# Five query and key pairs a layer by seven block products, with one of four weight combinations on GpSimd

## The chip, the cores and the metric

One core of a Trainium2 chip runs the whole program in one launch. The metric is the device time of that launch in microseconds (us). TensorE (PE in the profile) multiplies matrices, VectorE (DVE) and ScalarE (ACT) do elementwise work and read the results out of the accumulator banks (`ps`), GpSimd (POOL) does elementwise work and issues some transfers, and SyncE (SP) issues the transfers of the weights.

## The reference

Two blocks run one after the other on 256 tokens of 1024 features, in float32. The first (latent attention, pooling, two mixtures of experts) isn't touched. The second has two layers:

```python
h = rmsnorm(x, g_norm)
z = h @ w_in                 # 1024 x 13312, cut into dq dk dv dg lq lk lv lg mq mg mgate
o_a = diff_attention(dq, dk, dv, lam, bias)      # 8 heads, two score maps each
o_b = the softmax-weighted sum of dilated_group(lq, lk, lv) over three dilations, 4 heads
o_m = memory_attention(mq, mk, mv)               # 4 heads
merged = sigmoid(gates) * (the three, each times silu(its gate), each times its own matrix), added up
x = x + merged @ w_out
```

The change is in `h @ w_in` alone, in the columns that become dq, dk (1024 each) and lq, lk (1536 each).

## The kernel before

**Chunks.** `w_in` is read in 26 chunks of 512 columns (`CW`), 2 MB each, into a ring of four slots (`cslots`, `CRINGS = 4`). SyncE loads the chunk at position `i` of `PLAN` into slot `i % 4` as soon as the last product of position `i - 4` is done (`sp_second`). Chunks 0 to 3 (dq and dk) are loaded by two transfers each, in short runs of columns (`by_maps`, L486), the others by one (L489). `PLAN` gives the order: 4, 5, 6, 7, 0, 1, 2, 3, then 8 to 14 each beside one head of the differential attention (heads 0 to 6), 15, 16 (beside head 7), 17, 20, 21 and so on.

**Chunks taken by feature.** For chunks 0 to 3, 8 to 13 and 18 the result is wanted with features on the partitions. `product` (L607) holds a 128x128 piece of the weights and moves all 256 tokens past it: 32 such products a chunk, in two halves of a bank each, and ScalarE copies each half to `dqk` or `lqk` (L811, L814). Each float32 product is two instructions in the trace, so a chunk is 64.

**Pairs.** Where the result is wanted with tokens on the partitions, two neighbouring chunks are done as one pair by Winograd's scheme: weights and input are cut into 2x2 blocks, and seven block products (`pair_product`, units `u` = 0 to 6, L640) take the place of eight. Four combinations of the input blocks (S1, S2, S3, S4) are made once a layer; four combinations of the weight blocks are made by VectorE in place in the slots, each over 128x2048 numbers (`combine_w(i, j)`, L1089): `j` = 0 makes the weights of unit 3, `j` = 1 of unit 6, `j` = 2 of unit 4, `j` = 3 of unit 5. `j` = 2 overwrites a block that `j` = 1 reads. ScalarE copies out units 0, 1, 3 and 5; VectorE adds units 2, 4 and 6 to a first part (L1095) and adds parts together (L1099). Products take two banks in turn, so a unit waits until the bank of the unit two before it was taken.

**Heads.** Each head is a job laid between the products. On TensorE: `scores` (L557), then products, then `turn` (transposes of the weights of attention, L523), then products, then `values` (L584). On VectorE: `scale_max` (two scalings L1003 and two maxima L989), then `weigh` (from the reciprocal L1023 to the last of the L1031), and `gated` (L1043) once `values` is done. ScalarE does the exponentials and the squares. With a chunk by feature, one head goes with one chunk: scores, 16 products, turn, 16 products, values. In a pair, the first head's `turn` stands behind unit 1 and the second's behind unit 4; VectorE's list in `pair` is one fixed order, each step waiting for the last.

GpSimd's list in the second block (`pool_second`) holds the loads of the attention biases (L1330), two scalings a layer, and the loads of gains.

Of the kernel before, what the change touches and what calls it, by code (L numbers as in the profile page):

```python
# [77 lines left out]
def layer_plan():  # L78
# [13 lines left out]

PLAN = layer_plan()
PAIRS = [i for i, (c, _, _) in enumerate(PLAN)
         if c == ("br_diff", 0) or (c[0] == "w_in" and c[1] in (4, 6, 14, 16, 20, 22, 24))]
HALVES = [4 if c[0] in ("br_dil", "br_mem") or i in PAIRS else 3 if i - 1 in PAIRS else 2
# [16 lines left out]
for _i in PAIRS[2:]:  # L113
    COMBOS += (["diff x"] if _i == DIFF_PAIR else []) + [(_i, j) for j in range(4)]
OUT_COMBOS = ["first w", "second w", "s1", "s2", "s4", "fourth w", "third w", "s3"]
# [60 lines left out]
def build(nc, a, out):  # L176
    ctx = ExitStack()
    with ctx:
# [147 lines left out]
        turned_of = dict(diff=oaT, dil=obT, mem=omT, merged=mergedT)  # L326
        KH, COMBINED, TANHS = KD // 2, len(COMBOS), 20
        S1, S2, S3x = consts[:, P:P + KH * P], gap_rows[:, :], x_comb[:, 0:KH * P]
        S4_of = [arena[:, AW - 3 * P + k * P:AW - 2 * P + k * P] for k in range(3)] + [x_comb[:, KH * P:]]
        first_parts = {i: PT3[:, 0, :] if i == GATE else S3[:, 2, :] for i in PAIRS}  # L330
        S_dil = S3[:, 0:2, :].rearrange("p m k -> p (m k)").rearrange("p (t k) -> p t k", t=TT)
# [24 lines left out]
        def combined_for(l, what):  # L356

            return l * COMBINED + COMBOS.index(what) + 1

        tanh_parts = (S3[:, 0, :], PT3[:, 1, :], PT3[:, 2, :], S3[:, 1, :])  # L360
# [80 lines left out]
        def unit_at(i, u):  # L441

            return AT[i, u] if u < 4 else AT[i + 1, u - 4]

        def pair_outputs(i):

            c = PLAN[i][0][1]
            if c == 4:
                return [dv[:, t, cc * CW:(cc + 1) * CW] for t in range(TT) for cc in range(2)]
            if c == 0:  # L450
                return [merged[:, t, cc * CW:(cc + 1) * CW] for t in range(TT) for cc in range(2)]
            if c == 6:
# [61 lines left out]
        def pe_second(pe):  # L514
# [17 lines left out]
            def scores(l, kind, h, J):  # L532
                last = dict(diff=chunk_of("w_in", 3), dil=chunk_of("w_in", 17), mem=chunk_of("w_in", 18))[kind]
                if h == 0:
                    wait_taken(pe, l, last)
                    if kind == "mem":
                        pe.wait_ge(sem("mkv_in"), l * 32 + 32)
# [57 lines left out]
            def product(l, i, half, k0=0, k1=KD):  # L595
# [6 lines left out]
                w = cslots[s]  # L602
                if by_feature(name, c):
                    for u in range(2):
# [17 lines left out]
            def pair_product(l, i, u):  # L622
# [5 lines left out]
                if u == 1:  # L628
                    pe.wait_ge(sem("combined"), combined_for(l, "diff x" if is_diff(i) else ("x", 0)))
                if u > 2:  # L630
                    pe.wait_ge(sem("combined"), combined_for(l, (i, (0, 2, 3, 1)[u - 3])))
                pe.wait_ge(taken_of(l, n), products(l, n) // 2 + 1)
                (a11, a12, _, a22), (s1, s2, s3, _) = x_blocks(i), x_combined(i)
                for k in range(KH):
                    if i == VALUES and u == 1:
# [117 lines left out]

        def by_feature(name, c):
            return name == "w_in" and (c < 4 or 8 <= c < 14 or c == 18)

        def squares(act, l, t):
# [6 lines left out]
        def act_second(act):  # L764
# [36 lines left out]
            def take(l, i, half):  # L801
# [7 lines left out]
                taken = taken_of(l, n)  # L809
                if c < 4:  # L810
                    nc.scalar.copy(dqk[:, 4 * c + 2 * half:4 * c + 2 * half + 2, :], two).then_inc(taken, 1)  # L811
                elif 8 <= c < 14:
                    f = 4 * (c - 8) + 2 * half
                    nc.scalar.copy(lqk[:, f:f + 2, :], two).then_inc(taken, 1)  # L814
                elif c == 18:
                    nc.scalar.copy(mqT[:, 2 * half:2 * half + 2, :], two).then_inc(taken, 1)
                else:
                    nc.scalar.activation(mgt[:, half, :], bank, ACT.Tanh, scale=0.5).then_inc(sem("tanh_ready"), 1)

            def copy_product(l, i, u, dst):  # L820
                n = unit_at(i, u)
                act.wait_ge(sem("bank_full"), filled(l, n + 1))
                nc.scalar.copy(dst, ps[:, bank_at(l, n), :]).then_inc(taken_of(l, n), 1)  # L823

            def pair_tanh(l, i, j, which):
                c = PLAN[i][0][1]
                act.wait_ge(sem("pair_out"), 4 * (l * (len(PAIRS) - 1) + PAIRS.index(i) - 1) + j + 1)
                part = pair_outputs(i)[which]
# [5 lines left out]
            def take_pair(l, i, job_n):  # L834
# [21 lines left out]
                if job1:  # L856
                    act.wait_ge(sem("o_full2"), l * NJOB + job_n + 2)
                    take_turned([PT3[:, m, :] for m in range(TURNS[job1[0]])])
                if after1:
                    take_after(after1)  # L860
# [80 lines left out]
        def dve_lambda_dots(v, ch):  # L941
# [4 lines left out]
            ch(nc.vector.tensor_reduce(lam_dot.rearrange("p a b -> p (a b)"), lam_prod, X, ALU.add))  # L946
            v.sem_inc(sem("lam_dots"), 1)

        def dve_lambda(v, ch):

            v.wait_ge(sem("lam_exps"), 1)
            ch(nc.vector.tensor_tensor(lam_neg, lam_exp[:, :, 1], lam_exp[:, :, 0], ALU.subtract))
# [28 lines left out]
        def dve_second(v):  # L981
# [3 lines left out]
            for l in range(DEPTH):  # L985
# [95 lines left out]
                def combine_w(i, j):  # L1081
                    wa, wb = cslots[i % CRINGS], cslots[(i + 1) % CRINGS]
                    b11, b21, b12, b22 = (w[:, k0:k0 + KH, :] for w in (wa, wb) for k0 in (0, KH))
                    if j == 0:
                        wait_chunk(v, l, i + 1)
                    if j != 1:
                        v.wait_ge(sem("bank_full"), filled(l, unit_at(i, (0, 0, 1, 2)[j]) + 1))
# [4 lines left out]
                def add_product(i, u, dst):  # L1092
                    n = unit_at(i, u)
                    v.wait_ge(sem("bank_full"), filled(l, n + 1))
                    ch(nc.vector.tensor_tensor(dst, first_parts[i], ps[:, bank_at(l, n), :], ALU.add))  # L1095
                    v.sem_inc(taken_of(l, n), 1)
# [17 lines left out]
                def pair(i, job_n):  # L1114
# [7 lines left out]
                    combine_w(i, 0)  # L1122
                    combine_w(i, 1)
                    if job0 and job0[0] != "diff":
# [192 lines left out]
        def pool_second(pool):  # L1317
# [25 lines left out]
            def load_dil(part):  # L1343
# [804 lines left out]
        def _(act):  # L2148
# [30 lines left out]
            act.wait_ge(sem("lam_dots"), 1)  # L2179
            nc.scalar.activation(lam_exp, lam_dot, ACT.Exp).then_inc(sem("lam_exps"), 1)  # L2180
            for c in range(8):
# [463 lines left out]
```

## Time and profile before

| | |
|---|---|
| median of three runs | 2078.16 us (2077.25 to 2079.62) |
| profiled execution, first to last instruction | 2078.3 us |
| TensorE busy | 1822.0 us, 88% |
| VectorE busy | 756.2 us, 36% |
| ScalarE busy | 385.1 us, 19% |
| GpSimd busy | 127.6 us, 6% |
| TensorE's clock over the span, share of full | 0.956 |

The profiled execution lies inside the range of the three runs; no other time is given for it than its span. Busy shares are means over stages with quite different limits, so what counts for the change is the second block, from about 1130 us on. Busy time of a matmul runs from its first column to its modelled end, and neighbours overlap: the pace of a stream is its length over its count.

### The profile page before, as it was taken

How to read it: one execution, taken by the hardware profiler on the slowest of the kernel's cores; microseconds unless marked ns; L12 is line 12 of the kernel's file. 1: busy time of each engine (PE TensorE's matmuls, PEld its weight loads, DVE VectorE, ACT ScalarE, POOL GpSimd, SP SyncE). 2: the span in 40 equal slices, each digit the busy share in tenths (PEclk: the TensorE clock that was granted, in tenths of full speed). 3: DMA queues.
4: the chain of work that ended last, by engine and by line, in shares of the span. 5: the costliest groups of instructions: out<-in, count | busy, mean ns of one | idle time of the engine just before them, and what ended most of it. 6: DMA issues, size and time to landing. Idle time of an engine off the chain costs nothing.

```text
span 2078.3 us, 35046 instructions
## 1 busy us (share of the span) xinstructions
PE 1822.0 (88%) x15030; PEld 1208.6 (58%) x15030; DVE 756.2 (36%) x1288; ACT 385.1 (19%) x889; POOL 127.6 (6%) x186
## 2 busy tenths in 40 slices
PE   8998776777699877766769999999999999999998
PEld 4756455455557555554554588746554588746553
DVE  5651111111144111111105503473757503474656
ACT  4511011011022101100112112222221112222121
POOL 1200000000000000000001401200221001200000
PEclk9999988988899989889989999999999999999999
DMA  8599999999999999999998863443646563443331
GB/s 334 177 365 415 419 421 420 420 420 420 420 397 378 420 420 421 420 420 420 420 419 311 178 202 129 135 162 122 172 154 210 118 206 127 137 153 130 132 122 61
DMA packets 155639, 588.62 MB, mean 283 GB/s; under 512 B 16468, under 2 KB 34260, under 8 KB 106456
## 3 DMA queue, kind: packets, MB, share of 16 engines
q1 hardware_dynamic: 146936, 567.45, 70.9%
q0 software_dynamic: 8544, 18.89, 3.7%
q8 instruction: 120, 1.97, 0.4%
q14 instruction: 39, 0.32, 0.0%
HBM read 577.90 MB, written 8.39 MB: 282 GB/s over the span
## 4 chain that ended last, share of the span: by engine, by line
PE 62%; DMA 17%; SPq 12%; DVE 6%; issue 2%; ACT 1%; DVEq 0%; ACTq 0%
PE ps L640 17%; DMA ring<-in_moe_w_dram 16%; PE ps L607 15%; SPq L1397 8%; PE ps L1677 5%; SPq L1406 4%; PE ps L1657 3%; PE ps L1712 3%; PE ps L613 2%; PE ps L584 1%; PE ps L1968 1%; PE ps L617 1%; PE ps L523 1%; PE ps L557 1%; PE ps L1732 1%
## 5 line engine op out<-in xcount | busy, mean ns | idle before, releaser
L1677 PE MATMUL ps<-ring,xT 128*32 128x128 f32 x8192 | 302.8, 306 | 177.9 <-DMA ring<-in_moe_w_dram 171.9
L1677 PEld LDWEIGHTS ps<-ring,xT 128*32 128x32 f32 x8192 | 262.9, 121 | 243.7 <-DMA ring<-in_moe_w_dram 186.1
L607 PE MATMUL ps<-xT,ring 128*128 128x256 f32 x1408 | 310.1, 380 | 0.0
L607 PEld LDWEIGHTS ps<-xT,ring 128*128 128x128 f32 x1408 | 265.3, 190 | 39.7 <-issue 4.9
L2394 DVE TENSOR_TENSOR arena<-arena,ps 128x256 f32<-128x256 f32 x32 | 13.5, 421 | 558.3 <-ACT arena L2062 558.3
L1089 DVE TENSOR_TENSOR ring<-ring 128x2048 f32<-128x2048 f32 x64 | 146.7, 2292 | 15.6 <-PE ps L640 6.9
L640 PE MATMUL ps<-ring,xT 128*128 128x512 f32 x336 | 151.1, 594 | 0.5 <-ACT xT L774 0.5
L1712 PE MATMUL ps<-arena 128*32 128x512 f32 x768 | 120.1, 607 | 31.6 <-DVE arena L2394 31.6
L1330 POOL DMA_DIRECT2D ring<-gap_bias x160 | 96.4, 672 | 796.9 <-DMA ring<-in_w_in_dram 475.4
L1657 PE MATMUL ps<-arena,x_tm 128*128 128x128 f32 x1024 | 137.3, 291 | 0.0
L1657 PEld LDWEIGHTS ps<-arena,x_tm 128*128 128x128 f32 x1024 | 128.9, 205 | 10.8 <-issue 10.7
L2054 ACT COPY arena<-ps 128x512 f32<-128x512 f32 x32 | 18.7, 585 | 592.6 <-PE ps L1677 592.6
L2410 DVE TENSOR_TENSOR arena<-ps,arena 128x512 f32<-128x512 f32 x128 | 88.5, 691 | 89.1 <-PE ps L1732 80.5
L1732 PE MATMUL ps<-arena 128*128 128x512 f32 x240 | 111.0, 605 | 0.0
L1712 PE MATMUL ps<-ring,arena 128*32 128x512 f32 x256 | 90.5, 616 | 13.4 <-DVE arena L2394 13.4
L640 PEld LDWEIGHTS ps<-ring,xT 128*128 128x128 f32 x336 | 61.8, 190 | 68.4 <-issue 67.3
L640 PE MATMUL ps<-ring,arena 128*128 128x512 f32 x196 | 87.5, 593 | 0.5 <-DVEq L1079 0.5
L1712 PEld LDWEIGHTS ps<-arena 128*32 128x32 f32 x768 | 30.9, 111 | 80.4 <-issue 58.4
L1003 DVE SCALAR_TENSOR_TENSOR arena<-ps,ring 128x512 f32<-128x512 f32 x48 | 33.2, 691 | 116.8 <-PE ps L557 106.5
L1732 PEld LDWEIGHTS ps<-arena 128*128 128x128 f32 x240 | 43.1, 189 | 49.3 <-issue 49.3
L2402 DVE COPY arena<-ps 128x512 f32<-128x512 f32 x32 | 22.1, 691 | 122.1 <-PE ps L1712 122.1
L823 ACT COPY arena<-ps 128x512 f32<-128x512 f32 x64 | 36.9, 580 | 157.5 <-PE ps L640 157.2
(316 smaller groups left out, 2003.0 us busy)
## 6 DMA issues: line engine op xcount, KB each, us to landing
ring<-in_moe_w_dram SPq DMA_DIRECT2D x287, 1024.0 KB, 26.1
arena<-in_moe_w_dram SPq DMA_DIRECT2D x89, 1024.0 KB, 26.8
ring<-in_w_in_dram SPq DMA_DIRECT2D x44, 2048.0 KB, 8.5
ring<-in_w_in_dram SPq DMA_DIRECT2D x16, 1024.0 KB, 12.1
ring<-in_w_br_diff_dram SPq DMA_DIRECT2D x4, 2048.0 KB, 10.5
ring<-in_w_out_dram SPq DMA_DIRECT2D x4, 2048.0 KB, 8.0
arena<-in_moe_w_dram SPq DMA_DIRECT2D x14, 512.0 KB, 15.6
ring<-in_w_mem_kv_dram SPq DMA_DIRECT2D x3, 2048.0 KB, 18.9
```

Source lines behind the costliest of these rows:

```text
L607: m = nc.tensor.matmul(bank[:, u * T:(u + 1) * T], w[:, k, f * P:(f + 1) * P], xT[:, k, :], start=(k == 0), stop=(k == KD - 1))
L613: m = nc.tensor.matmul(bank, x_[:, k, t * P:(t + 1) * P], w[:, k, cc * CW:(cc + 1) * CW], start=(k == 0), stop=(k == KD // 2 - 1))
L640: m = nc.tensor.matmul(ps[:, bank_at(l, n), :], x_, w, start=(k == 0), stop=(k == KH - 1))
L1089: ch(nc.vector.tensor_tensor(dst, x0, x1, ALU.subtract))
L1330: pool.dma_start(dst, src).then_inc(sem("bias_in"), 16)
L1397: sp.dma_start(w[:, part * n1:(part + 1) * n1], src[layer, e].rearrange("(p k) f -> p (k f)", k=KD)).then_inc(got, 16)
L1406: sp.dma_start(w, a["moe_w2"][layer, e].rearrange("(p k) f -> p (k f)", p=P)).then_inc(got, 16)
L1657: m = nc.tensor.matmul(ps[:, 3 + half, (k % 4) * P:(k % 4 + 1) * P], x_kp[:, t, k, :], Pm[:, g % 2, t * P:(t + 1) * P], start=(t == 0), st ...
L1677: m = nc.tensor.matmul(ps[SL * q:SL * q + SL, g % 2, s * P:(s + 1) * P], xs[:, g % 2, k, s * SL:(s + 1) * SL], w[:, c0:c0 + 2 * P - 1:2], ...
L1712: m = nc.tensor.matmul(ps[SL * s:SL * s + SL, 5 + h, :], hT[:, s, k * SL:(k + 1) * SL], w[:, k * D + h * 512:k * D + h * 512 + 512], start ...
L1732: nc.tensor.matmul(ps[:, COMB[2 * t + h], :], C[:, t * P:(t + 1) * P], Y[:, h * 512:(h + 1) * 512], start=True, stop=True).then_inc(sem("c ...
L2410: nc.vector.tensor_tensor(part, ps[:, bank, :], part, ALU.add).then_inc(sem("acc_done"), 1)
```

## The change

Chunks 0 and 1, 2 and 3, 8 and 9, 10 and 11, 12 and 13 become pairs. Their products keep features on the partitions: a 128x128 piece of the (combined) weights is held and a block of 128 tokens is moved past it, so that a unit is 16 products of 128 columns (32 instructions) and a pair 7 units. In the three pairs beside heads, two heads go with one pair, VectorE makes combinations 0, 2 and 3, and GpSimd makes combination 1 (`third_w`) after combination 0; VectorE's combination 2 and TensorE's unit 6 wait for it. `scores` of head 0 waits until all outputs of pair (2, 3) are added up. Two semaphores of an early step become one.

```diff
 PLAN = layer_plan()
+BY_FEATURE = (0, 2, 8, 10, 12)
+BESIDE_MAPS = (8, 10, 12)
 PAIRS = [i for i, (c, _, _) in enumerate(PLAN)
-         if c == ("br_diff", 0) or (c[0] == "w_in" and c[1] in (4, 6, 14, 16, 20, 22, 24))]
+         if c == ("br_diff", 0) or (c[0] == "w_in" and c[1] in BY_FEATURE + (4, 6, 14, 16, 20, 22, 24))]
...
+        def as_taken(i, bank):
+
+            return bank.rearrange("p (f t) -> p f t", f=CW // P) if by_feature(i) else bank
...
+        def pair_outs(l, i, n):
+
+            return 4 * (l * (len(PAIRS) - 1) + PAIRS.index(i) - 1) + n
+
         def pair_outputs(i):
 
             c = PLAN[i][0][1]
+            if by_feature(i):
+                dst, f0 = (dqk, 4 * c) if c < 4 else (lqk, 4 * (c - 8))
+                return [dst[:, f0 + 4 * cc:f0 + 4 * cc + 4, t * P:(t + 1) * P] for t in range(TT) for cc in range(2)]
...
                     wait_taken(pe, l, last)
+                    if kind == "diff":
+                        pe.wait_ge(sem("pair_out"), pair_outs(l, chunk_of("w_in", 2), 4))
...
-                if by_feature(name, c):
+                if name == "w_in" and c == 18:
...
-                if u > 2:
+                if u == 6 and beside_maps(i):
+                    pe.wait_ge(sem("third_w"), third_ws(l, i))
+                elif u > 2:
                     pe.wait_ge(sem("combined"), combined_for(l, (i, (0, 2, 3, 1)[u - 3])))
                 pe.wait_ge(taken_of(l, n), products(l, n) // 2 + 1)
                 (a11, a12, _, a22), (s1, s2, s3, _) = x_blocks(i), x_combined(i)
+                if by_feature(i):
+                    w = (wa[:, :KH], wb[:, KH:], wa[:, KH:], wa[:, :KH], wb[:, KH:], wa[:, KH:], wb[:, :KH])[u]
+                    for f in range(CW // P):
+                        for k in range(KH):
+                            x_ = S4_of[k] if u == 1 else (a11, None, a12, s1, s2, a22, s3)[u][:, k, :]
+                            m = nc.tensor.matmul(ps[:, bank_at(l, n), f * P:(f + 1) * P], w[:, k, f * P:(f + 1) * P],
+                                                 x_, start=(k == 0), stop=(k == KH - 1))
+                    m.then_inc(sem("bank_full"), 1)
+                    return
...
-                if c < 4:
-                    nc.scalar.copy(dqk[:, 4 * c + 2 * half:4 * c + 2 * half + 2, :], two).then_inc(taken, 1)
-                elif 8 <= c < 14:
-                    f = 4 * (c - 8) + 2 * half
-                    nc.scalar.copy(lqk[:, f:f + 2, :], two).then_inc(taken, 1)
-                elif c == 18:
+                if c == 18:
...
                     act.wait_ge(sem("o_full2"), l * NJOB + job_n + 2)
                     take_turned([PT3[:, m, :] for m in range(TURNS[job1[0]])])
+                if job1 and job1[0] == "diff":
+                    square_head(l, job1[1], job_n + 1)
...
                     if j == 0:
                         wait_chunk(v, l, i + 1)
+                    if j == 2 and beside_maps(i):
+                        v.wait_ge(sem("third_w"), third_ws(l, i))
...
                     combine_w(i, 0)
-                    combine_w(i, 1)
+                    if not beside_maps(i):
+                        combine_w(i, 1)
...
+            def third_w(l, i):
+
+                wb = cslots[(i + 1) % CRINGS]
+                pool.wait_ge(sem("combined"), combined_for(l, (i, 0)))
+                nc.gpsimd.tensor_tensor(wb[:, :KH, :], wb[:, KH:, :], wb[:, :KH, :], ALU.subtract).then_inc(
+                    sem("third_w"), 1)
...
                 load_dil(0)
+                for c in BESIDE_MAPS:
+                    third_w(l, chunk_of("w_in", c))
                 pool.wait_ge(sem("max_ready2"), l * NJOB + DH // 2)
                 load_dil(1)
```

## Rows read from the trace of the kernel before

**Rows 1.** The page: busy tenths of TensorE and its granted clock, 40 slices.

```profile
PE   8998776777699877766769999999999999999998
...
PEclk9999988988899989889989999999999999999999
```

**Rows 2.** Two stretches: busy us per engine, granted clock, DMA share, GB/s.

```profile
1180.50:1235.90 55.40, 55.40 (x257) 48.45 (x255) 3.45 (x5) 5.36 (x9) 0.00 (x0) 1.00 0.80 209
1236.60:1335.00 98.40, 98.40 (x504) 85.25 (x504) 33.02 (x76) 26.34 (x86) 18.63 (x32) 1.00 0.43 139
```

**Rows 3.** Timeline of head 4: start us, us, engine, line, operation.

```profile
1302.22 1.13 PE L557 MATMUL ps<-arena 64*128 64x256 f32 x8
...
1303.90 0.69 DVE L1003 SCALAR_TENSOR_TENSOR arena<-ps,ring 128x512 f32<-128x512 f32 x1 [0.22 <-DVE arena L1043]
...
1306.30 0.69 DVE L989 TENSOR_REDUCE tiny<-arena 128x2 f32<-128x512 f32 x1
...
1307.22 0.17 DVE L1023 RECIPROCAL tiny<-tiny 128x2 f32<-128x2 f32 x1 [0.24 <-DVE tiny L989]
...
1308.74 1.00 DVE L1031 SCALAR_TENSOR_TENSOR arena<-arena,tiny 128x256 f32<-128x256 f32 x2
...
1318.62 1.13 PE L557 MATMUL ps<-arena 64*128 64x256 f32 x8
```

**Rows 4.** Streams of held 128x128 weights: timeline, and the page's weight loads.

```profile
1180.51 55.42 PE L607 MATMUL ps<-xT,ring 128*128 128x256 f32 x256
...
161.53 1.95 PE L1657 MATMUL ps<-arena,x_tm 128*128 128x128 f32 x16
...
L607 PEld LDWEIGHTS ps<-xT,ring 128*128 128x128 f32 x1408 | 265.3, 190 | 39.7 <-issue 4.9
```

**Rows 5.** The two transfers of chunk 1, first layer: issue, and time to landing.

```profile
L486 SPq DMA_DIRECT2D ring<-in_w_in_dram x2: 3957/5407/6857, 1168.2 to 1175.1; - x2
...
DMA to landing us min/median/max: 11.6/12.7/13.7
```

**Rows 6.** Timeline where pair (16, 17) follows pair (14, 15), with head 7.

```profile
1361.65 1.14 PE L557 MATMUL ps<-arena 64*128 64x256 f32 x8
...
1362.60 1.53 DVE L1099 TENSOR_TENSOR arena<-arena 128x512 f32<-128x512 f32 x2
...
1364.35 0.69 DVE L1003 SCALAR_TENSOR_TENSOR arena<-ps,ring 128x512 f32<-128x512 f32 x1 [0.22 <-DVE arena L1099]
...
1369.18 1.00 DVE L1031 SCALAR_TENSOR_TENSOR arena<-arena,tiny 128x256 f32<-128x256 f32 x2
...
1370.30 0.66 PE L523 MATMUL ps<-consts,arena 128*128 128x128 f32 x4 [0.45 <-DVEq L1032]
...
1370.41 2.29 DVE L1089 TENSOR_TENSOR ring<-ring 128x2048 f32<-128x2048 f32 x1 [0.22 <-DVE arena L1031]
```

**Rows 7.** Timeline of VectorE inside pair (14, 15), behind head 6's weights.

```profile
1342.77 7.17 DVE L1089 TENSOR_TENSOR ring<-ring 128x2048 f32<-128x2048 f32 x3 [0.22 <-DVE arena L1031]
...
1350.16 0.69 DVE L1095 TENSOR_TENSOR arena<-arena,ps 128x512 f32<-128x512 f32 x1 [0.22 <-DVE ring L1089]
...
1351.09 2.29 DVE L1089 TENSOR_TENSOR ring<-ring 128x2048 f32<-128x2048 f32 x1 [0.24 <-DVE arena L1095]
...
1353.61 0.62 DVE L1043 SCALAR_TENSOR_TENSOR arena<-ps,arena 128x128 f32<-128x128 f32 x2 [0.23 <-DVE ring L1089]
1354.38 0.69 DVE L1099 TENSOR_TENSOR arena<-arena 128x512 f32<-128x512 f32 x1
```

**Rows 8.** Timeline: GpSimd's one combination of two 128x2048 tensors, first block.

```profile
95.84 4.51 POOL L2589 TENSOR_TENSOR arena<-arena 128x2048 f32<-128x2048 f32 x1 [40.89 <-PE ps L1940]
```

**Rows 9.** First block: TensorE after an idle stretch (timeline), and two such stretches.

```profile
291.75 3.64 PE L1677 MATMUL ps<-ring,xT 128*32 128x128 f32 x64 [5.41 <-DMA ring<-in_moe_w_dram]
...
291.80:296.90 5.10, 5.10 (x71) 4.40 (x72) 0.00 (x0) 0.58 (x1) 0.00 (x0) 0.50 1.02 424
321.50:324.30 2.80, 2.75 (x53) 2.48 (x56) 0.00 (x0) 0.00 (x0) 0.00 (x0) 0.51 1.02 424
```

More of the change, by code:

```diff
@@ L93, with beside_maps @@
 PLAN = layer_plan()
+BY_FEATURE = (0, 2, 8, 10, 12)
+BESIDE_MAPS = (8, 10, 12)
 PAIRS = [i for i, (c, _, _) in enumerate(PLAN)
-         if c == ("br_diff", 0) or (c[0] == "w_in" and c[1] in (4, 6, 14, 16, 20, 22, 24))]
+         if c == ("br_diff", 0) or (c[0] == "w_in" and c[1] in BY_FEATURE + (4, 6, 14, 16, 20, 22, 24))]
+def beside_maps(i):
+    (name, c), _, _ = PLAN[i]
+    return name == "w_in" and c in BESIDE_MAPS
 HALVES = [4 if c[0] in ("br_dil", "br_mem") or i in PAIRS else 3 if i - 1 in PAIRS else 2
@@ L113 @@
 for _i in PAIRS[2:]:
-    COMBOS += (["diff x"] if _i == DIFF_PAIR else []) + [(_i, j) for j in range(4)]
+    COMBOS += (["diff x"] if _i == DIFF_PAIR else []) + [(_i, j) for j in range(4) if j != 1 or not beside_maps(_i)]
 OUT_COMBOS = ["first w", "second w", "s1", "s2", "s4", "fourth w", "third w", "s3"]
@@ L327, in build, with by_feature @@
         KH, COMBINED, TANHS = KD // 2, len(COMBOS), 20
+        def by_feature(i):
+            (name, c), _, _ = PLAN[i]
+            return name == "w_in" and c in BY_FEATURE
+        def as_taken(i, bank):
+            return bank.rearrange("p (f t) -> p f t", f=CW // P) if by_feature(i) else bank
         S1, S2, S3x = consts[:, P:P + KH * P], gap_rows[:, :], x_comb[:, 0:KH * P]
         S4_of = [arena[:, AW - 3 * P + k * P:AW - 2 * P + k * P] for k in range(3)] + [x_comb[:, KH * P:]]
-        first_parts = {i: PT3[:, 0, :] if i == GATE else S3[:, 2, :] for i in PAIRS}
+        first_parts = {i: as_taken(i, PT3[:, 0, :] if i == GATE else S3[:, 2, :]) for i in PAIRS}
         S_dil = S3[:, 0:2, :].rearrange("p m k -> p (m k)").rearrange("p (t k) -> p t k", t=TT)
@@ L358, in combined_for, with third_ws @@
             return l * COMBINED + COMBOS.index(what) + 1
+        def third_ws(l, i):
+            return l * len(BESIDE_MAPS) + BESIDE_MAPS.index(PLAN[i][0][1]) + 1
         tanh_parts = (S3[:, 0, :], PT3[:, 1, :], PT3[:, 2, :], S3[:, 1, :])
@@ L752, in pe_second @@
                 assert turned[0] == 2 + (l + 1) * NTURN - (0 if l + 1 < DEPTH else 2) and job_n == NJOB
-        def by_feature(name, c):
-            return name == "w_in" and (c < 4 or 8 <= c < 14 or c == 18)
         def squares(act, l, t):
@@ L822, in copy_product @@
                 act.wait_ge(sem("bank_full"), filled(l, n + 1))
-                nc.scalar.copy(dst, ps[:, bank_at(l, n), :]).then_inc(taken_of(l, n), 1)
+                nc.scalar.copy(dst, as_taken(i, ps[:, bank_at(l, n), :])).then_inc(taken_of(l, n), 1)
             def pair_tanh(l, i, j, which):
                 c = PLAN[i][0][1]
-                act.wait_ge(sem("pair_out"), 4 * (l * (len(PAIRS) - 1) + PAIRS.index(i) - 1) + j + 1)
+                act.wait_ge(sem("pair_out"), pair_outs(l, i, j + 1))
                 part = pair_outputs(i)[which]
@@ L946, in dve_lambda_dots @@
             ch(nc.vector.tensor_reduce(lam_dot.rearrange("p a b -> p (a b)"), lam_prod, X, ALU.add))
-            v.sem_inc(sem("lam_dots"), 1)
+            v.sem_inc(sem("lam_steps"), 1)
         def dve_lambda(v, ch):
-            v.wait_ge(sem("lam_exps"), 1)
+            v.wait_ge(sem("lam_steps"), 2)
             ch(nc.vector.tensor_tensor(lam_neg, lam_exp[:, :, 1], lam_exp[:, :, 0], ALU.subtract))
@@ L1094, in add_product @@
                     v.wait_ge(sem("bank_full"), filled(l, n + 1))
-                    ch(nc.vector.tensor_tensor(dst, first_parts[i], ps[:, bank_at(l, n), :], ALU.add))
+                    ch(nc.vector.tensor_tensor(dst, first_parts[i], as_taken(i, ps[:, bank_at(l, n), :]), ALU.add))
                     v.sem_inc(taken_of(l, n), 1)
@@ L2178, in _ @@
                     nc.scalar.copy(v_tm[:, t, c * 512:(c + 1) * 512], ps[:, 2 * t + c, :]).then_inc(sem("v_ready"), 1)
-            act.wait_ge(sem("lam_dots"), 1)
-            nc.scalar.activation(lam_exp, lam_dot, ACT.Exp).then_inc(sem("lam_exps"), 1)
+            act.wait_ge(sem("lam_steps"), 1)
+            nc.scalar.activation(lam_exp, lam_dot, ACT.Exp).then_inc(sem("lam_steps"), 1)
             for c in range(8):
```

## The prediction

> **What bounds the kernel now.** I read the page's busy tenths first: from slice 23 on, the second block, TensorE stands at 9 and its clock at full [rows 1]. Then the two stretches that the change rewrites. Chunks 0 to 3 take 55.40 us with TensorE busy in all of it and VectorE in 3.45; heads 0 to 5 with chunks 8 to 13 take 98.40 us, TensorE again busy throughout, VectorE 33.02 [rows 2]. So TensorE sets the time there, and work taken from it counts only while nobody else becomes late. That second question needs the order of the waits, so I read one head in the timeline: 16.40 us from one head's scores to the next (1302.22 to 1318.62) [rows 3], 32.8 for two. VectorE starts on the scores at 1303.90 and has the head's weights at 1309.74, 5.84 us later [rows 3]; the half chunk beside it hides that. The reader should see a chain of one head that fits under 6.9 us of products, with little to spare. The execution's 2078.3 us is the base of the sum; the median is 2078.16, so both are the same number here. About 0.2% (4 us) is what a measurement can tell from no change.
>
> **TensorE's products.** The stream of 256 columns runs at (55.42 - 0.38) / 255 = 0.216 us an instruction [rows 4], 0.38 being one instruction's own length: a chunk of 64 is 13.8 us, a pair's worth 27.6. Held 128x128 weights with 128 columns occur in the first block: 16 in 1.95 us, that is (1.95 - 0.275) / 15 = 0.112 each, 0.275 being the length of one [rows 4]. A unit of 32 is then 3.57 us, a pair of 7 units 25.0. Gain 2.6 us a pair if TensorE stays the bound, 26 us for the ten pairs.
>
> The Trainium skill, page "TensorE: Matmul & The Clock Gate", section "Back-to-back issue gap", speaks against this part: it has a stream of weight loads and matmuls go at about 81 ns for 128 columns and 131 for 512, so narrow ones cost far more a column. By it (an estimate: twice the pace of 256 columns, 0.43 us, for a 512-column instruction here, times 81/131) a 128-column instruction would take 0.27 us and a pair 59 us. The trace doesn't show that penalty [rows 4], so it enters only as a rival below.
>
> **Pairs without heads, (0, 1) and (2, 3).** TensorE: 55.25 before, 50.0 after, 5.3 less a layer. VectorE has four combinations of 2.29 [rows 7] and seven additions of 0.69 to 0.77, about 15 us under 25 us of products: hidden, even with four combinations. A new need is in the second chunk: unit 1 wants chunk 1 after 3.6 us, where before it was wanted after 13.8. Its last transfer is issued at 1175.1 and lands 11.6 later, at 1186.7 (13.7 would be 1188.8) [rows 5]; unit 1 is due at 1180.5 + 3.6 = 1184.1. A wait of 2.6 us, up to 4.7. The second layer's transfers are issued at the same place of the order, so I take the same there: -5.3 + 2.6 = -2.7 us a layer.
>
> **Pairs beside heads.** Here two heads stand in one pair, and VectorE's fixed order strings them up. I lay it out from the first head's scores, t = 0; a scores step is 1.1 us of TensorE [rows 3], units 0 and 1 end at 8.2, before the turn. The start is copied from the pair that follows a pair already [rows 6]: VectorE still adds up the last pair (to 2.5), scales from 2.70, has the head's weights at 8.53; TensorE's turn begins at 8.65; combination 0 runs from 8.76 to 11.05.
> - GpSimd's combination: the trace has none on the slots, but the first block's pass of the same kind and size takes 4.51 us [rows 8], against VectorE's 2.29 [rows 7]. With 0.2 for each handing over it is done at 15.8, VectorE at rest meanwhile. VectorE's own combination would have cost 2.44: done beside heads, GpSimd lengthens this chain by 2.5.
> - Combination 2 from 16.0 to 18.2. Queued behind its wait: the addition of unit 2 (to 19.2), which frees the bank for unit 4, so TensorE starts unit 4 at 19.2, 0.6 late; then the second head's scaling, 3.1 us by [rows 3] (1303.90 to 1306.99), to 22.3.
> - Combination 3 to 24.9, gated for the first head to 25.7, an addition to 26.6, with the gaps of [rows 7]. Then the second head's weigh, 2.52 us (1307.22 to 1309.74) [rows 3]: 29.2.
> - TensorE has finished unit 4 at 22.8 and its next instruction is the second head's turn, at 29.3: idle for 6.5 us. Then turn 0.45, unit 5, values 0.9, unit 6: end at 37.8, and the next pair begins.
>
> So 37.8 us for two heads, where TensorE's own work would be 25.0 + 2 x 2.6 = 30.2 (2.6 is 16.40 less the chunk's 13.8), and the kernel before takes 32.8: 5.0 us lost a pair. The first pair of a layer differs: its scores wait for all additions of pair (2, 3), 2.5 us [rows 6] and 0.2 for handing over, 2.7, against 0.7 before (1235.90 to 1236.60) [rows 2]; but VectorE is then free and scales 1.68 behind the scores [rows 3] instead of 2.70, 1.0 earlier, so 2.7 + 36.8 = 39.5. Three pairs: 39.5 + 2 x 37.8 = 115.1 against 98.4 + 0.7 = 99.1: +16.0 a layer. Pair (14, 15) now follows a pair too, and its first turn should wait as pair (16, 17)'s does, 0.45 [rows 6]: +0.5.
>
> **The clock.** In the first block TensorE idles 5.41 us for a transfer and then runs 5.10 us at a granted 0.50, the lower of its two levels; after another such idle it is 2.80 us at 0.51 [rows 9]. The new idle is 6.5 us, so I expect the same fall in each of the six pairs: about 4 us of work at half clock, 2.0 lost, and TensorE sets the pace there (unit 5 to unit 6). 6.0 a layer; bounds 0 and 2.6 a pair.
>
> **Edits at nothing.** The moved square of the second head ends before unit 6 does; GpSimd's second load of dilated biases now stands behind its third combination, but its reader is the third dilated head, behind three more pairs of positions; the merged semaphore acts before the second block. Without cover the first would cost 1 us a pair.
>
> **Sum.** A layer: +16.0 + 0.5 + 6.0 - 2.7 = +19.8; two layers +39.6: 2078.3 + 39.6 = 2118.
>
> **The rivals.**
> 1. The clock doesn't fall, or hardly. For it: an idle of 6.5 us stands in a busy stretch; against it: [rows 9]. Twelve less: 2106. A GpSimd pass shorter by a fifth would take 0.9 in each of six pairs, 5 more: 2101. Chance 0.25.
> 2. Not slower: VectorE's chain closes inside TensorE's time. Place: the second head's turn. TensorE reaches it at 22.8, with unit 4 unhindered at 21.8; VectorE at 29.2. The one item large enough is the 4.9 us that VectorE rests for GpSimd. If GpSimd's pass were hidden whole (begun while VectorE makes the first head's weights), the pair would take 32.9, with the clock taken as full, and the time come to about 2078, no change; that is the point from which it decides. With 7.5 us off the chain, TensorE is the bound again: 3 x 2.6 + 2.7 - 2.0 = 8.5 a layer, 2061. Against it: GpSimd waits for combination 0, which stands behind the weigh. Chance 0.12, of which faster 0.07.
> 3. Narrow products cost more than their columns, as the skill's section would have it. The nearest row that could set such a pace is the weight load's own 0.190 us [rows 4]: a pair would be 42.6 of TensorE's time, +15 in each of four pairs without heads and about +9.7 in each of six with them, some 2236. Against it: the same kind of load runs under 0.112 already [rows 4]. Chance 0.03.
>
> **How the numbers follow.** My forecast has 0.60: slower with the stall and the fall of the clock, 2118, with 2109 to 2131 as its own range: below by 1.5 us less a pair, above by 2.6 for the clock, 4.7 for the chunk and a fall of the clock at that wait too. Adding rival 1 takes the range down to 2096 and the hold to 0.85. Faster 0.07, same 0.05, slower 0.88.
>
> **What would show it.** L607 shrinks to chunk 18's 128 instructions; new products of 128x128 at 0.112 apart. VectorE idle of about 4.9 us released by POOL ahead of combination 2, six times; POOL's six subtractions at 4.5. TensorE idle 6 to 7 us before L523's turn, released by VectorE, six times, and the granted clock at 0.5 behind it; an idle of 2 to 3 us released by the transfer of chunk 1, twice. From the first head's scores to head 6's about 118 us a layer. The prediction is wrong if TensorE's idle before the turn is under 2 us, if POOL's pass is much off 4.5, or if the products are off 0.112.

## The result and the profile after

The changed kernel takes 2123.31 us (median of 4 runs, 2120.61 to 2126.19) against 2078.18 for the kernel before on the same chip: a ratio of 1.0217, 95% interval 1.0205 to 1.0229, 45.1 us slower. Forecast were 2118 and a range of 2096 to 2131. The profiled execution has a span of 2124.4 us (2078.3 before), and the 46.1 us between the two are what the stages below have to add up to.

The page of the changed kernel: busy time of each engine, TensorE's busy tenths and granted clock, and the chain that ended last.

```profile
span 2124.4 us, 37276 instructions
...
PE 1819.4 (86%) x15990; PEld 1234.3 (58%) x15990; DVE 883.1 (42%) x1392; ACT 385.0 (18%) x889; POOL 154.3 (7%) x192
...
PE   8998777677798777767779988899999997899998
...
PEclk9999898988899998899899999999999999999999
...
PE 50%; DMA 19%; SPq 12%; DVE 10%; issue 6%; ACT 2%; POOL 1%; DVEq 0%; ACTq 0%; POOLq 0%
```

Where [rows 1] have 9 from slice 23 on, TensorE now shows 8s and a 7: it waits in the second block. The clock's line shows next to nothing: a slice is 53 us wide, and the stretches at half clock are 3 to 10 us long. The same two stages as in [rows 2], both layers, now need four windows (us; busy of TensorE, its weight loads, VectorE, ScalarE, GpSimd; granted clock, DMA share, GB/s):

```profile
1178.60:1233.90 55.30, 51.94 (x449) 51.65 (x447) 29.38 (x24) 5.95 (x10) 0.00 (x0) 0.97 0.72 175
1236.70:1358.40 121.70, 101.88 (x792) 97.32 (x792) 66.57 (x105) 26.46 (x90) 32.03 (x35) 0.90 0.33 111
...
1675.10:1728.00 52.90, 50.39 (x449) 50.05 (x447) 29.39 (x24) 5.95 (x10) 0.00 (x0) 1.00 0.69 174
1730.80:1849.80 119.00, 100.79 (x792) 96.61 (x792) 66.50 (x105) 26.45 (x90) 32.06 (x35) 0.90 0.33 113
```

Beside heads 98.40 us became 121.70 and 119.00 (119.07 from scores to scores). TensorE is busy there for 101 to 102 of them, some at half clock (mean 0.90), and idle for 18 to 20. VectorE's work there doubled, from 33.02 to 66.5, and is still only a little over half of the time: no engine is full, a chain over three of them sets the pace. It is seen in the second pair of the first layer (timeline: start us, us, engine, line; in brackets the idle time before and what ended it):

```profile
1276.79 1.14 PE L588 MATMUL ps<-arena 64*128 64x256 f32 x8
...
1279.51 0.69 DVE L1039 SCALAR_TENSOR_TENSOR arena<-ps,ring 128x512 f32<-128x512 f32 x1 [0.25 <-DVE arena L1137]
...
1285.48 0.66 PE L552 MATMUL ps<-consts,arena 128*128 128x128 f32 x4 [0.21 <-DVEq L1068]
1285.58 2.29 DVE L1127 TENSOR_TENSOR ring<-ring 128x2048 f32<-128x2048 f32 x1 [0.22 <-DVE arena L1067]
1285.97 3.74 PE L672 MATMUL ps<-xT,ring 128*128 128x128 f32 x32
...
1288.01 4.52 POOL L1398 TENSOR_TENSOR ring<-ring 128x2048 f32<-128x2048 f32 x1 [36.17 <-DVEq L1128]
...
1290.53 1.14 PE L588 MATMUL ps<-arena 64*128 64x256 f32 x8
...
1292.56 2.29 DVE L1127 TENSOR_TENSOR ring<-ring 128x2048 f32<-128x2048 f32 x1 [4.69 <-POOL ring L1398]
...
1295.97 3.81 PE L672 MATMUL ps<-gap_rows,ring 128*128 128x128 f32 x32 [0.54 <-DVEq L1134]
1296.09 0.69 DVE L1039 SCALAR_TENSOR_TENSOR arena<-ps,ring 128x512 f32<-128x512 f32 x1 [0.32 <-DVE arena L1133]
...
1305.98 1.12 PE L552 MATMUL ps<-consts,arena 128*128 128x128 f32 x4 [6.20 <-DVEq L1068]
1306.88 6.14 PE L672 MATMUL ps<-xT,ring 128*128 128x128 f32 x32
```

From the first head's turn (1285.48) VectorE makes combination 0, rests 4.69 us for GpSimd, makes combination 2, and only then (1296.09) starts on the second head, whose scores TensorE made from 1290.53 on. TensorE waits 0.54 before unit 4 and 6.20 before the second head's turn, and behind that wait a unit of 32 takes 6.14 us in place of 3.74: half clock, as this window says (granted clock 0.52).

```profile
1306.00:1312.20 6.20, 6.20 (x31) 6.20 (x32) 1.38 (x2) 0.59 (x1) 0.00 (x0) 0.52 0.00 0
```

The waits behind it over the whole second block (us in total, times, longest), and GpSimd's passes (ns, minimum, median, maximum):

```profile
PE ps L552 <- DVEq L1068: 37.3, 14, 6.3
...
PE ps L672 <- DMA ring<-in_w_in_dram: 5.9, 2, 3.4
...
DVE ring L1127 <- POOL ring L1398: 28.1, 6, 4.7
...
L1398 POOL TENSOR_TENSOR ring<-ring x6: 4511/4516/4521, 1247.3 to 1820.3; 128x2048 f32<-128x2048 f32 x6
```

The turns wait 37.3 us, of which 34.7 are the second heads' six in these pairs. The "14" counts short waits of other turns too. By stages, each time the distance of two starts in the timelines (for chunks 0 to 3, from their first product to head 0's scores; layer 1 / layer 2):

| stage | before | forecast | after |
|---|---|---|---|
| chunks 0 to 3, to head 0's scores | 56.1 / 56.1 | 55.4 / 55.4 | 58.1 / 55.7 |
| heads 0 to 5 with chunks 8 to 13 | 98.4 / 98.4 | 118.4 / 118.4 | 121.7 / 119.1 |
| head 6 with pair (14, 15) | 26.6 / 26.6 | 27.1 / 27.1 | 27.5 / 27.5 |

After minus before, from the starts before rounding, is +47.3 in these stages; the second block began 1.9 us earlier, since the first block, which isn't touched, ran shorter in this execution, and 0.7 was lost between the layers and behind them: +46.1, the difference of the two spans. The first product of chunk 0 stands between 1175.8 and 1180.7 us in the traces of this case, so a us or two of a time can come from there.

### The profile page after: what moved, and what is told of

Its sections match the earlier page's. It is cut to its first block, busy times and chain, and to the rows that moved or that the text cites. A ratio compares the mean times of both kernels' runs of the same rounds, so it can differ in the third digit from the quotient of the medians.

```text
span 2124.4 us, 37276 instructions
## 1 busy us (share of the span) xinstructions
PE 1819.4 (86%) x15990; PEld 1234.3 (58%) x15990; DVE 883.1 (42%) x1392; ACT 385.0 (18%) x889; POOL 154.3 (7%) x192
## 4 chain that ended last, share of the span: by engine, by line
PE 50%; DMA 19%; SPq 12%; DVE 10%; issue 6%; ACT 2%; POOL 1%; DVEq 0%; ACTq 0%; POOLq 0%
DMA ring<-in_moe_w_dram 17%; PE ps L682 15%; SPq L1445 7%; PE ps L672 6%; PE ps L1725 5%; SPq L1454 4%; PE ps L1705 3%; PE ps L1760 3%; PE ps L644 3%; DVE ring L1127 2%; PE ps L2016 1%; PE ps L638 1%; PE ps L648 1%; POOL ring L1398 1%; PE ps L552 1%
## 5 line engine op out<-in xcount | busy, mean ns | idle before, releaser
L1127 DVE TENSOR_TENSOR ring<-ring 128x2048 f32<-128x2048 f32 x98 | 224.6, 2292 | 56.0 <-POOL ring L1398 28.1
L672 PE MATMUL ps<-xT,ring 128*128 128x128 f32 x960 | 128.2, 299 | 0.0
L672 PEld LDWEIGHTS ps<-xT,ring 128*128 128x128 f32 x960 | 125.7, 215 | 3.3 <-issue 3.3
L2102 ACT COPY arena<-ps 128x512 f32<-128x512 f32 x32 | 18.8, 586 | 593.0 <-PE ps L1725 593.0
L1133 DVE TENSOR_TENSOR arena<-arena,ps 128x512 f32<-128x512 f32 x78 | 53.6, 687 | 136.9 <-PE ps L682 83.6
L857 ACT COPY arena<-ps 128x512 f32<-128x512 f32 x104 | 60.3, 581 | 253.9 <-PE ps L682 155.8
L1137 DVE TENSOR_TENSOR arena<-arena 128x512 f32<-128x512 f32 x104 | 76.4, 735 | 18.0 <-ACT arena L857 3.5
L552 PE MATMUL ps<-consts,arena 128*128 128x128 f32 x288 | 43.3, 288 | 39.9 <-DVEq L1068 37.3
L1760 PEld LDWEIGHTS ps<-arena 128*32 128x32 f32 x768 | 30.6, 111 | 80.5 <-issue 58.5
```

Of the source, the lines that this page charges most:

```text
L672: m = nc.tensor.matmul(ps[:, bank_at(l, n), f * P:(f + 1) * P], w[:, k, f * P:(f + 1) * P], x_, start=(k == 0), stop=(k == KH - 1))
L1127: ch(nc.vector.tensor_tensor(dst, x0, x1, ALU.subtract))
L1137: ch(nc.vector.tensor_tensor(dst, dst, src, ALU.add))
L1760: m = nc.tensor.matmul(ps[SL * s:SL * s + SL, 5 + h, :], hT[:, s, k * SL:(k + 1) * SL], w[:, k * D + h * 512:k * D + h * 512 + 512], start ...
```

## The experiments

The theory: the pair beside heads is a chain through VectorE that GpSimd's combination and the second head's weights lengthen beyond TensorE's work, and the idle time before the second turn costs the clock besides. Its rivals: dearer narrow products, the pairs without heads, and a stall to which GpSimd adds nothing. For pairs, a number per two heads is the distance between the scores of heads 0, 2, 4 and 6.

**VectorE makes all four combinations.**

```diff
-BESIDE_MAPS = (8, 10, 12)
+BESIDE_MAPS = ()
```

> VectorE makes all four combinations beside heads too; GpSimd makes none. Theory A (the second head's turn waits for VectorE's serial list, and GpSimd's 4.5 us with its two handings is one item of it, in the place of 2.4 us of VectorE's own): the list gets 2.5 us shorter in each of six pairs, TensorE's idle before the second turn falls from 6.2 to about 3.7 us but stays, about 2108 us (2100 to 2112). Rival B (waiting for GpSimd is the whole loss): the idle goes, about 2080 us or less. Rival C (narrow products are what costs): no change, 2123 us, or more.

Measured: 2105.4 us, ratio 1.0130 (1.0113 to 1.0147); 37.3 to 37.8 us per two heads behind the first pair, where the changed kernel has 40.4 to 41.0. From the first head's turn to the second's it is 18.40 us (1281.16 to 1299.56) in place of 20.50, and the turns' waits fall:

```profile
PE ps L552 <- DVEq L1068: 28.4, 14, 4.9
```

So GpSimd's help costs 18 of the 45 us, and 27 are lost without it: in this order, two heads in one pair are a chain that is too long for VectorE even alone. Whether VectorE alone would do in a better order was not run.

**Each part alone.** First only the pairs beside heads (chunks 0 to 3 as in the kernel before), then only the pairs without heads.

```diff
-BY_FEATURE = (0, 2, 8, 10, 12)
+BY_FEATURE = (8, 10, 12)
...
```

> Only chunks 8 to 13 become pairs; chunks 0 to 3 are taken as before the change. Theory A: nearly the whole loss stays, since it sits in the pairs beside heads: 2119 to 2123 us, TensorE's idle of 6.2 us before the second turn unchanged. Rival C (narrow products cost more than their columns, in every pair alike): about four tenths of the loss goes with four of ten pairs, about 2105 us.

```diff
-BY_FEATURE = (0, 2, 8, 10, 12)
-BESIDE_MAPS = (8, 10, 12)
+BY_FEATURE = (0, 2)
+BESIDE_MAPS = ()
...
```

> Only chunks 0 to 3 become pairs; chunks 8 to 13 are taken as before the change. Theory A: the products gain 5.3 us a layer, the wait for chunk 1, the wait for the last additions before the first scores and the half clock behind both take it back: 2078 to 2081 us. Rival C: slower, 2090 us or more. Rival D (the waits are covered): 2068 us.

Measured: 2122.85 us (1.0211, 1.0194 to 1.0228) with the pairs beside heads alone, 2081.52 (1.0014, 1.0004 to 1.0024) with the others alone. The whole loss sits beside the heads. The pairs without heads, forecast at -2.7 a layer before the wait for the scores is counted, gave nothing: 57.7 and 54.1 us to head 0's scores, and in layer 1 the first two heads take 34.5 in place of 32.8. In layer 1 the wait for chunk 1 (3.04 us) and the one before the first scores (2.72) are both followed by products at half clock; in layer 2 the waits are 0.91 and 2.72, neither is followed by half clock, and the stage is 2.0 faster than before. (This trace is of an execution of 2077.62 us, the shortest of ten.)

**TensorE kept busy before the second turn.** Six products of an identity, whose results are used nowhere, fill the wait.

```diff
+                if beside_maps(i):
+                    for _ in range(6):
+                        nc.tensor.matmul(ps[:, 4, :], ident, consts[:, 0:CW], start=True, stop=True)
```

> The changed kernel with six products of the identity into a free bank (5.2 us) laid in front of the second head's turn in each of the six pairs; their result is used nowhere. Theory A with the clock as a cost of its own: the wait for VectorE stays as long, but TensorE isn't idle, its clock stays at full behind it, and unit 5 takes 3.6 us instead of 5.5 to 5.9: about 2.5 us less a pair, 2107 to 2112 us. Rival E (the clock costs nothing here, the time behind the turn is set by others): 2123 us.

Measured: 2111.43 us (1.0156, 1.0139 to 1.0173), 37.8 to 38.2 per two heads behind the first pair. The filling ends 1.04 us ahead of the turn, and the window behind it is at full clock:

```profile
1298.95 5.32 PE L710 MATMUL ps<-consts 128*128 128x512 f32 x12
1305.31 0.66 PE L552 MATMUL ps<-consts,arena 128*128 128x128 f32 x4 [1.04 <-DVEq L1071]
1305.80 3.74 PE L672 MATMUL ps<-xT,ring 128*128 128x128 f32 x32
```

```profile
1305.30:1311.00 5.70, 5.69 (x51) 5.69 (x52) 1.38 (x2) 1.11 (x6) 0.00 (x0) 1.00 0.01 3
```

Against the 40.4 to 41.0 of the changed kernel the clock alone costs about 2.8 us a pair (1.0 in the first pair of layer 2), and the pair without it is 37.8, the forecast's own number. Of the 15.0 us that the six pairs win, 1.3 are lost again in chunks 0 to 3 of layer 2 (57.0 in place of 55.7), and in this trace the second block begins 2.1 later; the time falls by 11.9.

**The second head's weights ahead of combination 3.**

```diff
+                    if beside_maps(i):
+                        weigh(*job1, job_n + 1)
                     combine_w(i, 3)
...
-                    if job1:
+                    if job1 and not beside_maps(i):
                         weigh(*job1, job_n + 1)
```

> Only VectorE's order is changed in the pairs beside heads: the second head's weigh stands ahead of combination 3, the gating of the first head and one addition. Theory A (a serial list on VectorE, of which GpSimd's wait is one item): the turn comes about 4 us earlier, but then unit 5 waits for combination 3; a pair takes about 35.6 us instead of 40.5, with two idles of about 2 us each: 2097 us (2092 to 2104). Rival B (the wait for GpSimd alone is the cause): GpSimd's wait is untouched, so about 2120 us.

Measured: 2105.38 us (1.0140, 1.0121 to 1.0160), outside the range expected; 37.2 to 37.9 us for five of the six pairs. The one wait became two, 2.27 before the turn and 1.78 before unit 5, which now waits for combination 3. I had taken waits of that length to leave the clock alone; two so close together did not: unit 5 took 5.39 us in place of 3.74. In the first pair of layer 2, which has only the wait of 1.78, it took 3.84.

**GpSimd's combination ahead of the chain.** GpSimd waits only for the second chunk. The combinations are the same four matrices made in another order: VectorE's first adds GpSimd's result to `b11` (the old combination 2), its second takes that from `b22` (the old combination 0).

```diff
-                pool.wait_ge(sem("combined"), combined_for(l, (i, 0)))
+                wait_chunk(pool, l, i + 1)
...
-                    if j == 2 and beside_maps(i):
+                    if j == 0 and beside_maps(i):
                         v.wait_ge(sem("third_w"), third_ws(l, i))
...
+                    op = ALU.subtract
+                    if beside_maps(i):
+                        dst, x0, x1 = ((b11, b12, b11), None, (b22, b22, b11), (b21, b21, b11))[j]
+                        op = ALU.subtract if j else ALU.add
```

> GpSimd makes its combination as soon as the chunk is loaded, a pair ahead; the other combinations are made from it (2 as the sum of it and the first block, then 0 and 3 from 2), three on VectorE as before, in its old order. Theory A: GpSimd's 4.9 us leave the list; the idle before the second turn falls to about 3 us, a pair takes 33.6 us and up to 1.7 for the clock: 2086 us (2080 to 2094), still slower than the kernel before, since the second head's weigh remains behind combination 3. Rival B (GpSimd's wait is the whole loss): faster than before, about 2062 us.

Measured: 2094.66 us (1.0085, 1.0068 to 1.0102), just above the range expected. The trace is of the shortest of four executions: 2086.71 us at a mean granted clock of 0.955, where the others took 2093.80 to 2099.16 at 0.948 to 0.951. In it two heads take 33.0 to 34.6. VectorE's first two combinations now stand back to back, GpSimd's pass for the next pair runs beside the scaling, and the six waits before the second turns are halved, from 34.7 to 17.3 us in all:

```profile
1280.75 4.73 DVE L1134 TENSOR_TENSOR ring<-ring 128x2048 f32<-128x2048 f32 x2 [0.25 <-DVE arena L1070]
...
1286.15 4.53 POOL L1405 TENSOR_TENSOR ring<-ring 128x2048 f32<-128x2048 f32 x1 [31.59 <-DMA ring<-in_w_in_dram]
...
1297.10 0.66 PE L552 MATMUL ps<-consts,arena 128*128 128x128 f32 x4 [2.96 <-DVEq L1071]
```

This takes 28.7 us off the changed kernel, where e1, without GpSimd, takes 18: what GpSimd cost was the place of its pass in the chain more than the pass. (Beside VectorE the pass isn't free either: see the last section.)

**Both edits together**, the early pass and the earlier weights:

> Both of these edits: GpSimd's combination early, the second head's weigh ahead of combination 3. Theory A: the turn comes when TensorE gets there, unit 5 waits about 1 us for combination 3, a pair takes about 31.6 us with the clock at full: 2070 us (2064 to 2076), faster than the kernel before by what ten pairs gain less the waits at chunk 1 and at the first scores. Rival C (narrow products cost more): not below 2078 us.

Measured: 2075.64 us (0.9989, 0.9980 to 0.9999), no change by 0.2%, and 31.1 to 32.7 per two heads. The wait before the second turn is gone and a short one stands before unit 5:

```profile
1291.16 0.60 PE L552 MATMUL ps<-consts,arena 128*128 128x128 f32 x4
1292.61 3.84 PE L675 MATMUL ps<-xT,ring 128*128 128x128 f32 x32 [0.85 <-DVEq L1135]
```

**And chunk 1 wanted later.** In pair (0, 1) unit 2, which needs only chunk 0, goes ahead of unit 1.

```diff
-ORDER += [(i, half) for i in range(4, LASTS) for half in range(HALVES[i])]
+FIRST = 4
+ORDER += [(FIRST, u) for u in (0, 2, 1, 3)]
+ORDER += [(i, half) for i in range(FIRST + 1, LASTS) for half in range(HALVES[i])]
...
-                pair_product(l, i, 1)
+                pair_product(l, i, 2 if i == FIRST else 1)
```

(and `pair_product(l, i, 2)` and VectorE's addition of unit 2 to match)

> As the run with both edits, and in pair (0, 1) unit 2 goes ahead of unit 1, since it needs chunk 0 alone; VectorE adds it up behind combination 0. Theory A: the wait of 2.5 to 3.4 us for chunk 1 and the half clock behind it go, 3 to 5 us a layer at most: about 7 us under that run, 2063 us. If the transfer isn't what unit 1 waits for: no difference.

Measured: 2071.19 us (0.9966, 0.9955 to 0.9976), 4.5 less than with both edits, where about 7 were expected. The wait for chunk 1 is 0.84 us in layer 1, and 55.2 and 52.9 us lead to head 0's scores (57.5 and 54.1 with both edits). But the first pairs of heads take 34.1 and 32.7 in place of 32.7 and 31.1: the wait of 2.7 us before the first scores is still there, and half clock is behind it in both layers.

**And TensorE kept busy before the first scores**, with three products whose results are used nowhere.

```diff
                 if h == 0:
+                    if kind == "diff":
+                        for _ in range(3):
+                            nc.tensor.matmul(ps[:, 4, :], ident, consts[:, 0:CW], start=True, stop=True)
```

> As the run with the unit order changed, and three products of the identity (2.6 us, into a free bank, used nowhere) laid under the wait of 2.7 us ahead of each layer's first scores. If an idle of that length costs clock by itself: TensorE stays at full clock behind it, the first pair of each layer takes about 31.5 us instead of 32.7 to 34.1, about 3 us less in all, 2068 us. If the half clock there isn't on the path: no difference.

Measured: 2068.91 us (0.9957, 0.9944 to 0.9971), the best version: 9.2 us faster than the kernel before and 54.4 faster than the changed one. Its first pairs take 31.1 in both layers, and heads 0 to 5 of layer 1 (the same columns as the windows above) 94.50 us at full clock:

```profile
1231.90:1326.40 94.50, 91.79 (x792) 87.79 (x792) 66.66 (x105) 26.31 (x90) 27.71 (x34) 1.00 0.44 143
```

**GpSimd makes a second combination**, combination 3, after combination 2 and unit 2, on top of that version. Unit 5 waits for it.

```diff
...
+            def fourth_w(l, i):
+
+                wa = cslots[i % CRINGS]
+                pool.wait_ge(sem("combined"), combined_for(l, (i, 0)))
+                pool.wait_ge(sem("bank_full"), filled(l, unit_at(i, 2) + 1))
+                nc.gpsimd.tensor_tensor(wa[:, KH:, :], wa[:, KH:, :], wa[:, :KH, :], ALU.subtract).then_inc(
+                    sem("third_w"), 1)
...
-                    combine_w(i, 3)
+                    if not beside_maps(i):
+                        combine_w(i, 3)
```

> As that, and GpSimd makes combination 3 too, behind combination 2 and unit 2; VectorE makes two. Theory A: unit 5 no longer waits 0.7 to 1.5 us for combination 3, a pair takes about 30.8 us, 5 us less in all, 2063 us. If GpSimd and VectorE hold each other up where they now overlap (its pass was 4.5 us alone and 4.7 to 4.9 beside VectorE), or GpSimd is done later than 22 us into the pair: no gain, or a loss.

Measured: 2074.82 us (0.9987, 0.9978 to 0.9996), 5.9 slower than without it. The third pair of each layer, behind which no early pass follows, takes 30.6 us, TensorE's own work and 0.4. The first two take 34.1 to 34.9, because the two passes now follow each other and VectorE's scaling runs into the second:

```profile
1276.54 4.88 POOL L1428 TENSOR_TENSOR ring<-ring 128x2048 f32<-128x2048 f32 x1 [25.47 <-PE ps L682]
...
1278.40 0.69 DVE L1049 SCALAR_TENSOR_TENSOR arena<-ps,ring 128x512 f32<-128x512 f32 x1 [0.46 <-PE ps L593]
1279.12 0.69 DVE L1035 TENSOR_REDUCE tiny<-arena 128x2 f32<-128x512 f32 x1
...
1281.39 4.51 POOL L1420 TENSOR_TENSOR ring<-ring 128x2048 f32<-128x2048 f32 x1
...
1281.93 4.51 DVE L1072 TENSOR_SCALAR arena<-arena,tiny 128x256 f32<-128x256 f32 x2
...
1288.06 0.72 PE L554 MATMUL ps<-consts,arena 128*128 128x128 f32 x4 [2.37 <-DVEq L1078]
...
1316.72 0.76 DVE L1072 TENSOR_SCALAR arena<-arena,tiny 128x256 f32<-128x256 f32 x2
```

The same two instructions take 0.76 us in the third pair and 4.51 here, and the turn behind them is 2.37 late; from 1288.5 to 1291.9 TensorE then runs at half clock. Moving work from VectorE to GpSimd stopped paying not because GpSimd was full (two passes are 9.4 us of a pair's 34.8), but because here VectorE's instruction could not run beside GpSimd's.

## Why the prediction was right, and where its sizes were off

- **The cause and the place: right.** The chain was foreseen link by link. TensorE's wait before the second head's turn was forecast at 6.5 us; it is 6.2 to 6.3 behind the first pair (5.5 and 4.3 in the first ones). VectorE's rest for GpSimd: 4.9 forecast, 4.69 measured. GpSimd's pass: 4.51, taken from the first block, 4.52 measured. The pair of 37.8 us at full clock is what the filled kernel shows.
- **Narrow products: right.** 32 instructions in 3.74 us are (3.74 - 0.275) / 31 = 0.112 us each, as in [rows 4]. By the Trainium skill, page "TensorE: Matmul & The Clock Gate", section "Back-to-back issue gap", they would have been dearer a column; the trace does not agree, and rival 3 falls.
- **The clock: the mechanism right, the size too small.** The step that said "about 4 us of work at half clock, 2.0 lost" is one of the two terms that missed most: 15.0 us over the six pairs by the filled kernel, against 12.0. The clock fell in all six. In layer 1 each stretch at half clock is 6.8 us long and begins in the last 1.5 us of the wait (1264.1 to 1270.9, 1305.1 to 1311.9, 1346.1 to 1352.9), with 5.3 to 5.9 us of TensorE's work in it, and the filled kernel prices it at 2.8 a pair. Only in the first pair of layer 2 is it 3.4 us, with 1.0 lost. The forecast had the length from two stretches of another stage [rows 9], 2.80 and 5.10 us, and took about the middle; the bound of 2.6 was too low too. Rival 1, the clock that doesn't fall, is out.

```profile
1305.10:1311.90 6.80, 5.92 (x28) 5.93 (x29) 2.11 (x4) 0.59 (x1) 0.00 (x0) 0.50 0.00 0
...
1759.10:1762.50 3.40, 3.40 (x19) 3.40 (x18) 0.78 (x2) 0.59 (x1) 0.00 (x0) 0.50 0.00 0
```

- **Chunks 0 to 3: the wait right, what follows it missed.** Chunk 1's wait was forecast at 2.6 us and is 3.36 and 2.51. In layer 1 the clock was then at half from 1185.6 to 1189.0, and it was at half from 1236.8 to 1240.2 and from 1731.8 to 1735.2 behind the 2.72 and 2.71 us wait before the first scores (2.7 forecast). The forecast charged the clock only behind the long waits. Together +3.0 us over two layers.

```profile
1185.70 1.65 PE L672 MATMUL ps<-arena,ring 128*128 128x128 f32 x6 [3.36 <-DMA ring<-in_w_in_dram]
...
1236.71 2.01 PE L588 MATMUL ps<-arena 64*128 64x256 f32 x8 [2.72 <-DVEq L1144]
```

- **Pair (14, 15):** +0.5 forecast, +0.9 measured, in both layers.
- **The sum.** Against +39.6 the heads' pairs are 3.9 above (40.0 forecast in two layers, 43.9 measured), chunks 0 to 3 are 3.0 above and pair (14, 15) 0.8: 47.3, less the 1.2 that lie outside these stages. All three misses have one sign, and the largest part of them is time at half clock.
- **Rival 2, not slower.** It was put down to one condition: GpSimd's pass hidden whole, with 32.9 us a pair at full clock and 2078 in all. e6 hides it. In its trace, at full clock behind all six waits of 2.59 to 3.76 us, a pair takes 33.0 to 34.6, so the chain was priced about right; but that execution took 2086.71 us, and the median is 2094.66. The condition alone was not enough: it left a wait of 2.6 us a pair, and by their granted clocks the other executions lost clock (last section), which the rival put at nothing; that they lost it behind these waits is likely, not shown. With the earlier weights (e7) the 2078 that it gave is reached. Its far end, 2061 with TensorE as the bound, was not reached; the best version has 2068.91.

What stays open: why a wait of about 2 to 4 us is followed by half clock in some cases and not in others (below), and whether four combinations on VectorE in e7's order would do as well as GpSimd's early pass.

## What to carry to other kernels

Work that is handed to another engine must leave the chain as well as the engine: here the same pass cost 18 us in the middle of VectorE's order (2123.3 against 2105.4 without it) and saved 10.7 when it waited only for its data (2094.7). Before two consumers of one engine are put into one stage, lay out that engine's order against the other engine's work; fewer products help only if nothing in that order becomes late. A wait of TensorE is to be priced with the clock behind it (2.8 us on top of 6.2 here), and a few idle products in the gap can be cheaper than the gap.

## What the runs showed of the hardware

**VectorE and GpSimd hold each other up.** In e10 a scaling of 128x256 on VectorE, begun 0.5 us after GpSimd's pass over two 128x2048 tensors, ended only after that pass: its line has these times over the whole run (ns).

```profile
L1072 DVE TENSOR_SCALAR arena<-arena,tiny x32: 352/353/4278, 1234.2 to 1831.4; 128x256 f32<-128x256 f32 x32
```

An addition of two tensors in SBUF, the memory of `arena` and `ring`, was held too. In the timeline of the best version, in front of head 0, a 128x512 addition that takes 0.69 us otherwise took 4.27 and ended at 1223.40, after GpSimd's pass (1222.85), which itself began inside a combination of VectorE and took 5.00:

```profile
1216.18 2.29 DVE L1139 TENSOR_TENSOR ring<-ring 128x2048 f32<-128x2048 f32 x1 [0.24 <-DVE arena L1145]
1217.85 5.00 POOL L1417 TENSOR_TENSOR ring<-ring 128x2048 f32<-128x2048 f32 x1 [51.31 <-DMA ring<-in_w_in_dram]
1219.13 4.27 DVE L1149 TENSOR_TENSOR arena<-arena 128x512 f32<-128x512 f32 x1 [0.65 <-ACT arena L865]
```

In e6 it was a combination: the third of a pair, begun inside GpSimd's pass (1757.40 to 1761.94), took 3.45 us in place of 2.29, and the wait before the turn behind it is that run's longest, 3.76 where the shortest is 2.59.

```profile
1757.40 4.54 POOL L1405 TENSOR_TENSOR ring<-ring 128x2048 f32<-128x2048 f32 x1 [31.55 <-DMA ring<-in_w_in_dram]
1760.64 3.45 DVE L1134 TENSOR_TENSOR ring<-ring 128x2048 f32<-128x2048 f32 x1 [0.24 <-DVE tiny L1028]
```

Not every instruction is held: in e10's timeline above, the scaling of the scores from the accumulator banks (1278.40) and the search for their maximum (1279.12) take their usual 0.69 us inside GpSimd's pass of 4.88.

The Trainium skill, page "GPSIMD Engine Reference", section "8. Key points", says that GpSimd shares its SBUF interfaces with VectorE and that instructions of VectorE with two SBUF inputs, or in a mode with two ports, contend with it. The runs agree for the addition and the combination, which have two inputs in SBUF; whether the scaling, which has one and a number per row, ran in such a mode no trace here shows. They show, too, that here this is no slowdown by a part: what is held ends only after GpSimd has ended, the short addition 0.55 us after it and the combination 2.15 us. In the changed kernel it costs nothing, since VectorE rests while GpSimd works.

**The clock fell behind short waits too, but not always.** Waits of 3.36, 2.72 and 2.71 us in the changed kernel and of 2.27 with 1.78 in e5 were followed by half clock, of 3.4 us in the changed kernel; so were four of 2.04 to 2.74 before second turns in e10. The wait of 2.51 for chunk 1 was not, and neither were the six of 2.59 to 3.76 before the second turns in the trace of e6. There it is 8.62 to 8.63 us from such a turn to the next pair's scores whether the wait was short or long (turn 0.45, two units of 3.57 and values 0.9 at full clock are 8.5), here behind the longest:

```profile
1768.37 0.66 PE L552 MATMUL ps<-consts,arena 128*128 128x128 f32 x4 [3.76 <-DVEq L1071]
1776.99 1.13 PE L588 MATMUL ps<-arena 64*128 64x256 f32 x8
```

The length of the wait alone does not tell these cases apart, and neither does its place in the program: in e3 the wait of 2.72 us before the first scores is followed by half clock in layer 1 and not in layer 2. The executions of one kernel differ too: the other three of e6 show a granted clock of 0.948 to 0.951 where the profiled one shows 0.955. An estimate from these means and their spans: 18 to 31 us more at half clock, half of it lost, so 9 to 15 us; they took 7 to 12 us longer. Behind which waits it fell in them no trace shows. One trace of a kernel that leaves such waits can miss what they cost.
